# The low part of a weight split in four pieces inside the recurrence of a hybrid encoder step

## What was changed

`split_slot` gets a number of pieces. The four calls inside `pool_hgrn` pass 4: the low part is then made by four subtractions of 256 columns each in the place of one of 1024. The cast stays whole, the semaphore is raised by the last piece, and no wait stands between the pieces. All other slots keep one piece.

```diff
-        def split_slot(pool, l, s):
+        def split_slot(pool, l, s, pieces=1):
...
             nc.gpsimd.tensor_copy(high, raw[:, at % RAW, :]).then_inc(high_split, 1)
             pool.wait_ge(high_split, at + 1)
-            nc.gpsimd.tensor_tensor(low, raw[:, at % RAW, :], high.bitcast(F32), ALU.subtract).then_inc(weights_split, 1)
+            width = KT * P // pieces
+            for c in (slice(j * width, (j + 1) * width) for j in range(pieces)):
+                ins = nc.gpsimd.tensor_tensor(low[:, c], raw[:, at % RAW, c], high[:, c].bitcast(F32), ALU.subtract)
+            ins.then_inc(weights_split, 1)
...
-            split_slot(pool, l, SLOT_OF["gate", 2, HG_GATE])
+            split_slot(pool, l, SLOT_OF["gate", 2, HG_GATE], 4)
...
-                    split_slot(pool, l, SLOT_OF["gate", 2, HG_GATE + 1 + i // len(LEVELS)])
+                    split_slot(pool, l, SLOT_OF["gate", 2, HG_GATE + 1 + i // len(LEVELS)], 4)
```

## The program it belongs to

```python
def hgrn_chunk(S, q, k, v, logf):
    lc = jnp.cumsum(logf, axis=1)
    diff = lc[:, :, None] - lc[:, None, :]
    decay = jnp.where(causal, jnp.exp(jnp.minimum(diff, 0.0)), 0.0)
    a = jnp.einsum('bthc,bshc,btshc->bhts', q, k, decay)
    o = jnp.einsum('bhts,bshv->bthv', a, v) + jnp.einsum('bthc,bhcv->bthv', q * jnp.exp(lc), S)
...
merged = (jax.nn.sigmoid(ga) * (o_fox.reshape(B, T, BRANCH_W) @ w_branch[0])
          + jax.nn.sigmoid(gb) * (o_mla.reshape(B, T, BRANCH_W) @ w_branch[1])
          + jax.nn.sigmoid(gc) * (o_hg.reshape(B, T, BRANCH_W) @ w_branch[2]))
```

## The kernel as it stood

| | |
|---|---|
| median of 3 runs | 2682.97 us (2681.39 to 2684.69) |
| profiled execution, its own time | 2684.98 us |
| span of the profiled execution | 2683.0 us, 43622 instructions |
| PE busy | 2551.6 us (95%) |
| DVE busy | 1078.9 us (40%) |
| ACT busy | 724.4 us (27%) |
| POOL busy | 1212.7 us (45%) |
| low parts on POOL (line 736) | 313, mean 2534 ns, 793.1 us |
| casts on POOL (line 734) | 313, mean 1081 ns, 338.3 us |
| chain that ended last | PE 83%, DVE 9%, ACT 4%, issue 3%, DMA 1%, POOL 1% |

### Its profile

One profiled execution on the slowest core, in us unless ns is written; L12 is line 12 of the kernel. 1 busy time (PEld: TensorE's weight loads), 2 busy tenths in 40 slices (PEclk: granted clock), 3 DMA queues, 4 the chain that ended last, 5 costly groups with the idle time before them and its releaser, 6 DMA issues.

```text
span 2683.0 us, 43622 instructions
## 1 busy us (share of the span) xinstructions
PE 2551.6 (95%) x18694; PEld 2382.5 (89%) x18694; DVE 1078.9 (40%) x1747; ACT 724.4 (27%) x1696; POOL 1212.7 (45%) x700
## 2 busy tenths in 40 slices
PE   8999999998899899999999999999988998999998
PEld 7878976997799799999998789679978988999998
DVE  6442223377644341221383321324786344311224
ACT  2053123134423430010122522331253135210112
POOL 4412521564465255565553034216554741655653
PEclk9999999999999999999999999899999999999999
DMA  5403410230143123333234133103302430332232
GB/s 174 132 21 92 115 50 9 80 91 24 50 154 93 45 77 89 88 87 87 79 112 128 36 90 90 43 17 88 81 25 87 130 101 17 95 87 87 87 87 73
DMA packets 354537, 214.61 MB, mean 80 GB/s; under 512 B 22317, under 2 KB 347241, under 8 KB 353705
## 3 DMA queue, kind: packets, MB, share of 16 engines
q1 hardware_dynamic: 320488, 179.73, 23.5%
q10 hardware_dynamic: 33856, 32.10, 3.8%
HBM read 196.09 MB, written 15.71 MB: 79 GB/s over the span
## 4 chain that ended last, share of the span: by engine, by line
PE 83%; DVE 9%; ACT 4%; issue 3%; DMA 1%; POOL 1%; SPq 0%; ACTq 0%; DVEq 0%; POOLq 0%
PE psum L802 20%; PE psum L800 20%; PE psum L801 19%; PE psum L903 2%; PE psum L942 2%; PE psum L812 1%; PE psum L1227 1%; PE psum L1115 1%; PE psum L1038 1%; PE psum L846 1%; DVE square_sum_and_rs L2210 1%; PE psum L848 1%; PE psum L847 1%; PE psum L829 1%; PE psum L831 1%
## 5 line engine op out<-in xcount | busy, mean ns | idle before, releaser
L734 POOL CAST w_hi<-w_raw 128x1024 fp32r<-128x1024 f32 x313 | 338.3, 1081 | 1312.3 <-PE psum L802 1124.3
L736 POOL TENSOR_TENSOR w_lo<-w_raw,w_hi 128x1024 fp32r<-128x1024 f32 x313 | 793.1, 2534 | 25.1
L800 PE MATMUL psum<-h_hi,w_hi 128*128 128x272 f32 x2656 | 772.8, 291 | 6.5 <-POOL w_lo L736 3.5
L802 PE MATMUL psum<-h_hi,w_lo 128*128 128x272 f32 x2656 | 771.0, 290 | 0.0
L801 PE MATMUL psum<-h_lo,w_hi 128*128 128x272 f32 x2656 | 766.2, 288 | 0.0
L800 PEld LDWEIGHTS psum<-h_hi,w_hi 128*128 128x128 f32 x2656 | 502.6, 189 | 10.6 <-issue 5.6
L801 PEld LDWEIGHTS psum<-h_lo,w_hi 128*128 128x128 f32 x2656 | 503.0, 189 | 0.7 <-issue 0.5
L802 PEld LDWEIGHTS psum<-h_hi,w_lo 128*128 128x128 f32 x2656 | 501.6, 189 | 0.0
L800 PE MATMUL psum<-r_hi,w_hi 128*128 128x272 f32 x1584 | 459.8, 290 | 9.0 <-DVE hE L2304 3.3
L802 PE MATMUL psum<-r_hi,w_lo 128*128 128x272 f32 x1584 | 461.3, 291 | 0.0
L801 PE MATMUL psum<-r_lo,w_hi 128*128 128x272 f32 x1584 | 457.5, 289 | 0.0
(11 more groups left out here) (407 smaller groups left out, 3964.2 us busy)
## 6 DMA issues: line engine op xcount, KB each, us to landing
w_raw<-in_w_in SPq DMA_DIRECT2D x116, 512.0 KB, 3.8
w_raw<-in_w_up SPq DMA_DIRECT2D x64, 512.0 KB, 4.0
w_raw<-in_w_down SPq DMA_DIRECT2D x64, 512.0 KB, 4.0
w_raw<-in_w_branch SPq DMA_DIRECT2D x24, 512.0 KB, 3.4
w_raw<-in_w_out SPq DMA_DIRECT2D x16, 512.0 KB, 4.1
x_kept<-x SPq DMA_DIRECT2D x2, 2176.0 KB, 10.6
x<-x_kept SPq DMA_DIRECT2D x2, 2176.0 KB, 9.0
fKc<-in_cache_fox_k ACTq DMA_DIRECT2D x4, 1024.0 KB, 8.1
```

What stands on the lines that cost most here:

```text
L734: nc.gpsimd.tensor_copy(high, raw[:, at % RAW, :]).then_inc(high_split, 1)
L736: nc.gpsimd.tensor_tensor(low, raw[:, at % RAW, :], high.bitcast(F32), ALU.subtract).then_inc(weights_split, 1)
L800: pe.matmul(dst, whi[:, k, :], hi[:, k, c0:c1], start=k == 0, stop=False)
L802: last = pe.matmul(dst, wlo[:, k, :], hi[:, k, c0:c1], start=False, stop=k == kt - 1)
```

## Expected

The prediction took the recurrence's span as set by a ring of GpSimd, ScalarE, VectorE and TensorE, everything behind as bound by TensorE. (0.4 + 1.4 + 1.4) x 2 layers = 6.4 us; 2683.0 - 6.4 = 2676.6 us, range 2671.5 to 2684.5.

## Measured

New time over old: 0.9964, so close to no change.

| | kernel before | changed kernel |
|---|---|---|
| median of 6 runs | 2682.18 us (2679.5 to 2687.74) | 2674.07 us (2670.54 to 2675.39) |
| ratio | | 0.9964, 95% interval 0.9951 to 0.9976 |
| span of the profiled execution | 2683.0 us | 2672.4 us |
| PE / DVE / ACT / POOL busy | 2551.6 / 1078.9 / 724.4 / 1212.7 us | 2548.5 / 1072.2 / 725.4 / 1223.6 us |
| instructions on POOL | 700 | 724 |

The change makes the kernel 8.1 us faster; the forecast was 6.4 us.

A forecast was written before the change was run, and what follows sets the result against it.

The forecast's parts named there:

- the engines' part: Whole forecast gain, from the recurrence's splits: (0.4 + 1.4 + 1.4) x 2 layers = 6.4 us.
- VectorE gets in at a boundary: In each low part of the recurrence: the long scaling ends near 653.2 instead of 655.1; called the open point.
- The term of heads 1 and 2: Splits behind heads 1 and 2 in the recurrence: each gives back about 1.4 us, in each of 2 layers.
- The step that failed: Next scaling in the recurrence runs among the later pieces, ending near 655.5, where it ended at 656.94.
- The term of head 0: Split behind head 0: TensorE is busy with the gate product until 632.45, so only some 0.4 us is won.
- The split ahead of the recurrence: Split before the first head: lies under TensorE's work and gives nothing.
- The strongest counter-case: VectorE kept out at every boundary, starts of about 0.2 us a piece: 3.6 us over six splits, 2686.6 us; slower 0.05.
- The step that left out the stages behind: Stages behind the recurrence: everything there is bound by TensorE and keeps the gain; no term of its own.

## Looking back

### Why the forecast held, and which of its terms were off

The forecast was 2676.6 us (6.4 us less), range 2671.5 to 2684.5; the kernel takes 2674.07 us (8.1 us less). The time and the direction held, the terms of the sum did not all: the engines' part was put too high (6.4 us, measured 4.4 us), and some 3 us of gain in later stages were not foreseen. That the sum came within 1.7 us is in part luck.

**Main cause.** The recurrence runs in a ring: GpSimd's difference, ScalarE's exponential, VectorE's scaling, TensorE's product. VectorE's scaling could not proceed while GpSimd subtracted a low part, and TensorE waited for that scaling. With one subtraction of 1024 columns the scaling took 2.63 us, with four of 256 it takes 0.97 us. The proof is the kernel with four subtractions of 976, 16, 16 and 16 columns: scaling 2.53 us, time 2679.62 us where the kernel before took 2679.88 us. This accounts for 4.4 of the 8.1 us; the rest is taken up below. Where the pieces were put at two more splits of each layer as well, behind the last head, the kernel took 9.65 us less again. The Trainium skill, "SBUF — State Buffer", section on SBUF's two separate sides, calls the port pair that VectorE and GpSimd share an exclusive lock held for a whole instruction; the 2.63, 2.53, 0.97 and 0.46 us (the last with a low part of 16 columns), each close to the length left of GpSimd's instruction and VectorE's own 0.43 us, agree with it.

**VectorE gets in at a boundary.** This was left open, since a copy ahead of the recurrence had lasted 4.34 us through a subtraction and two memsets. It held at all six splits inside the recurrence, those behind heads 0, 1 and 2 of each layer (behind head 0 it was a scaling of `hkd` that fell from 2.34 to 0.70 us), and at the split ahead of it, where the copy fell to 0.79 us.

**The term of heads 1 and 2 was too large.** Put at 1.4 us a split, it measured 0.96 us at equal clock. The step that failed took the second scaling to end 3.2 us after the low part begins; it ended after 3.67 us. It waits for a piece of its own (0.96 us instead of 0.43), and the low part, stretched by three starts and VectorE's turns, lasts 3.37 us instead of 2.55.

**The term of head 0 was too large as well**, 0.4 us forecast and 0.28 us measured in layer 1, but its reason held: in both kernels TensorE was busy with its gate product right up to the first level product (at 632.58 before; the 632.45 of the forecast is where the last gate matmul starts). In layer 0 the term came out at 0.11 us in one trace of the changed kernel and 0.52 us in the other.

**The split ahead of the recurrence gives nothing**, as forecast. With that split alone in pieces the kernel took 2679.91 us (kernel before 2679.88 us; by the ratio, 0.998 to 1.0004, some us stay possible), and the first difference came 16.88 us after its cast as before.

**The strongest counter-case was priced too high.** It let each piece add 0.2 us to the low part and all of it to the ring, 0.6 us a split. In the kernel with its one long piece first the start does cost 0.21 us, but a head grew by only 0.21 us in all, and that kernel was no slower.

**The step that left out the stages behind.** The forecast took everything behind the recurrence to be bound by TensorE, with nothing to gain or lose there. The engines' part in the recurrence is 4.4 us (2.2 us a layer), and yet 8.1 us came out, and 8.7 us when both kernels were run again. The kept traces tell where most of the rest lies. Three have no early boundary in the splits behind heads 0, 1 and 2 (the kernel before, the one with 976 columns first, the one with only the first split in pieces), three have one (the changed kernel twice, and the one with only those splits in pieces):

| both layers together, us | no early boundary | early boundary |
|---|---|---|
| cast ahead of the heads to third cast behind the last head | 224.1, 224.7, 224.1 | 220.2, 219.5, 220.0 |
| the stages right behind (to the casts at 797.61 and 2097.29 us of the changed kernel) | 155.8, 156.2, 155.7 | 152.7, 152.7, 152.7 |

The first row falls by 4.4 us on average, falls of the clock inside the recurrence and behind its last head included. The second falls by 3.2 us: 7.6 us in all. In each of the first three traces one layer is some 3 us longer in the second row. There GpSimd's cast and low part came ahead of VectorE, whose addition `U` took about 1.5 us instead of 0.73, and TensorE stood idle 1.80 us for it and then ran for a while at the lower clock (in a fourth layer with this order the clock stayed at 1.00 and only 0.5 us was lost). In the layers without it the clock had fallen to 0.68 to 0.75 over the 5 us behind an idle time of 2.01 us a little earlier, and the cast, which waits for TensorE, came some 1.5 us later and behind VectorE; with the clock at 1.00 in that place the cast came first. This holds in all 16 layers of the eight traces (ten of the first kind, six of the second). So it is again a hold-up by GpSimd, and by these rows the clock decides, through the timing, whether it happens; no run sets the clock apart to prove it. Whether the change brings the better order about or three traces had it by chance stays open: the kernel with two more splits in pieces had the bad order in both layers and was still the fastest.

### What to carry to other kernels

When one engine's long instruction holds up another's short ones on the ring, look at how long the short one takes beside its usual time (2.63 us against 0.43): that difference is what smaller pieces can win, less a piece's length, the added starts (0.21 us each) and what the next short operations then wait. Look at every long instruction that runs against such a ring, the ones behind its last turn too: here the two left whole in each layer, four in all, were worth about as much (9.65 us) as the six inside. Size such a gain on intervals at equal clock, put the clock in the forecast as a term of its own, and look in the stages behind for other places where the same two engines meet, whose order a shift of a microsecond or two can turn.

### What the runs showed of the hardware beyond what was expected

- TensorE's idle time costs more than its length. In the changed kernel it stood idle 2.38 us at the last head, and the next 7.19 us of work ran at a granted clock of 0.56, part of it at the 1.2 GHz level; with 0.77 us idle in its place the same work ran at 1.00 in 4.35 us. The Trainium skill, "TensorE: Matmul & The Clock Gate", Part 1, has the clock depend on how busy TensorE has been of late; these two rows agree with it.
- VectorE got in between subtractions, and between a subtraction and the next cast, though no semaphore wait parts the pieces; but the copy of 4.34 us came in neither between a subtraction and the memset behind it nor between two memsets. It lasted 4.34 us in the kernel before and again where that split was whole; with pieces of 976, 16, 16 and 16 columns it lasted 2.35 us. Why is open: no run here tells it.
- A higher clock can make a stage longer. Behind layer 1's recurrence, in the 5 us from TensorE's idle time of 2.01 us on, the granted clock was 1.00 in the kernel before and 0.74 in the changed one; the stretch around it took 56.84 us and 53.66 us, since at the higher clock GpSimd's cast was released 1.6 us sooner (4.97 us after the one before it, against 6.60 us) and got ahead of VectorE.
